# A hybrid decoder layer on one core: the gate projection moved behind f, in native fp32, among the level steps

## What was changed

The gz groups no longer stand between iv and f. They come after f, as native fp32 matmuls from the restored h (no split of the gz weights on ACT and DVE), one group and then two level steps, over all four heads: heads 0 and 1 go on with what is left of their levels, heads 2 and 3 do all of theirs there. The 16 ada steps are spread anew: iv takes five instead of three, gz none instead of four, and each of the four f groups of heads 0 and 1 one instead of one per head. The two `head` steps move to the end of the list. `restore`, and POOL's zeroing of the score buffer, wait for the end of iv.

```diff
     for a in range(NT):
         fill("iv", a)
-        if a in (0, 3, 6):
+        if a in (0, 1, 3, 5, 7):
             ada_step()
-    for r in range(4):
-        split("gz", r)
-    for h in range(HEADS):
-        fill("gz", h, 0)
-        ada_step()
-        fill("gz", h, 1)
 
     steps.append(("restore",))
     pair = lambda hs, ms: [("level", m, h) if m > 1 else ("base", h) for m in ms for h in hs]
-    early = pair((0, 1), (1, 2, 4, 8, 16))
+    lower, upper = pair((0, 1), (1,) + LEVELS), pair((2, 3), (1,) + LEVELS)
     for h in range(HEADS):
-        fill("f", h, 0)
-        if h >= 2:
-            steps += early[:2]
-            early = early[2:]
-        else:
-            ada_step()
-        fill("f", h, 1)
-        if h >= 2:
-            steps += early[:3]
-            early = early[3:]
+        for half in range(2):
+            fill("f", h, half)
+            if h < 2:
+                ada_step()
+            else:
+                steps += lower[:2 + half]
+                lower = lower[2 + half:]
         steps.append(("prep", h))
     while pending:
         ada_step()
-    rest = pair((2, 3), (1,) + LEVELS)
-    first_pair = early + pair((0, 1), (32, 64))
-    for i in range(max(len(rest), len(first_pair))):
-        steps += first_pair[i:i + 1] + rest[i:i + 1]
-        if i == len(first_pair) + 2:
-            steps.append(("head", 0))
-        if i == len(first_pair) + 5:
-            steps.append(("head", 1))
+    rest = []
+    for i in range(len(upper)):
+        rest += lower[i:i + 1] + upper[i:i + 1]
+    for h in range(HEADS):
+        for half in range(2):
+            fill("gz", h, half)
+            steps += rest[:2]
+            rest = rest[2:]
+    steps.append(("head", 0))
+    steps += rest
+    steps.append(("head", 1))
     return steps
...
-SPLIT = ["xr", "yr", "q", "iv", "gz"]
-PIECES = SPLIT + ["f"]
+SPLIT = ["xr", "yr", "q", "iv"]
+WHOLE = ["f", "gz"]
+PIECES = SPLIT + WHOLE
...
             pool.wait_ge(proj_done, GROUPS[("iv", NT - 1, 0)] + 1)
             pool.memset(pbuf.rearrange("p a b -> p (a b)"), 0.0).then_inc(p_zero, 1)
...
-                if name == "f":
+                if name in WHOLE:
                     return mm(out_, ring[n % 2][:, k, c], hT[:, k, t], start=k == 0, stop=k == KD - 1)
```

More of the change, by code:

```diff
@@ L192, in build @@
     win_hi = {n: halves(f"w_{n}_hi", kb, KD, HALF) for n, kb in (("xr", 80), ("yr", 144), ("iv", 112))}
-    win_hi["q"], win_hi["gz"] = win_hi["yr"], win_hi["iv"]
+    win_hi["q"] = win_hi["yr"]
     ring_lo = halves("ring_lo", 0, 2 * KD, HALF)
@@ L548, in _ @@
                 pool.dma_start(ada_half, ada_v[:, :, c:c + 256]).then_inc(ld_ada, 16)
-            pool.wait_ge(proj_done, GROUPS[(SPLIT[-1], HEADS - 1, 1)] + 1)
+            pool.wait_ge(proj_done, GROUPS[("iv", NT - 1, 0)] + 1)
             pool.memset(pbuf.rearrange("p a b -> p (a b)"), 0.0).then_inc(p_zero, 1)
@@ L649, in split_high @@
                         act.wait_ge(ob_ready, CT)
-                    elif name == "gz":
-                        act.wait_ge(proj_done, GROUPS[("iv", NT - 1, 0)] + 1)
                 act.activation(win_hi[name][:, 2 * r:2 * r + 2, :], ring[n % 2][:, 2 * r:2 * r + 2, :], ACT.Copy).then_inc(whi_ready, 1)
@@ L1008, in _ @@
                 elif kind == "restore":
-                    dve.wait_ge(proj_done, GROUPS[(SPLIT[-1], HEADS - 1, 1)] + 1)
+                    dve.wait_ge(proj_done, GROUPS[("iv", NT - 1, 0)] + 1)
                     for k in range(KD):
@@ L1491, in _ @@
                         pe.wait_ge(evac_done, g + len(together) - 3)
-                    if group == (name, 0, 0) and name == "f":
+                    if group == (name, 0, 0) and name in WHOLE:
                         pe.wait_ge(ld_ring[n % 2], 16 * (n // 2 + 1))
@@ L1497, in _ @@
                                 pe.wait_ge(restored, k + 1)
-                            elif k % 2 == 0:
+                            elif name in SPLIT and k % 2 == 0:
                                 pe.wait_ge(wlo_ready, 4 * n + k // 2 + 1)
```

## What the kernel has to compute

```python
mod = jax.nn.silu(c) @ w_ada[l] + b_ada[l]                  # 6 vectors of 1024: the "ada rows"
h = rmsnorm(x, g_pre_mix[l]) * (1.0 + sc1) + sh1
proj = h @ w_in[l]                                          # 1024 x 3072
q, fz, iv, gz, xr, yr = jnp.split(proj, [...])              # each 1024 x 512
f = lb + (1.0 - lb) * jax.nn.sigmoid(fz)
k_in = (1.0 - lb) * jax.nn.sigmoid(-fz)
o_a = hgrn2_chunkwise(silu(q), k_in, iv, log(f))            # 4 heads; S_t = diag(f_t) S_{t-1} + k_t v_t^T, o_t = S_t^T q_t
o_a = rmsnorm(o_a, hgrn_norm_g[l]) * jax.nn.silu(gz)        # gz is first needed here
hr = rg_lru(causal_dwconv(xr, ...), ...)                    # the other branch, done before the heads
o_b = rmsnorm(hr * gelu(yr), rg_norm_g[l])
mix = concatenate([o_a, o_b]) @ w_out[l]
x = x + gt1 * rmsnorm(mix, g_post_mix[l])
h = rmsnorm(x, g_pre_ffn[l]) * (1.0 + sc2) + sh2
y = hier_moe(h, ...)                                        # 32 experts, top 2: the last 700 us of the kernel
return x + gt2 * rmsnorm(y, g_post_ffn[l])
```

## The kernel as it stood

| | before |
|---|---|
| profiled execution | 1281.4 us (span 1279.6) |
| granted TensorE clock, mean | 0.952 |
| PE busy | 1152.9 us, 90% |
| DVE busy | 933.7 us, 73% |
| ACT busy | 685.5 us, 54% |
| POOL busy | 255.8 us, 20% |
| chain that ended last | PE 78%, DVE 12%, DMA 3%, ACT 3% |
| iv ends, split of gz | 274.3 us, matmuls of gz from 277.2 us |
| gz ends, f begins | 325.1 us, 326.8 us |
| f ends | 402.2 us |
| outputs of the first head begin | 464.9 us |

### One profiled run, no edit

One profiled execution on the slowest core, in us unless ns is written; L12 is line 12 of the kernel. 1 busy time (PEld: TensorE's weight loads), 2 busy tenths in 40 slices (PEclk: granted clock), 3 DMA queues, 4 the chain that ended last, 5 costly groups with the idle time before them and its releaser, 6 DMA issues.

```text
span 1279.6 us, 14405 instructions
## 1 busy us (share of the span) xinstructions
PE 1152.9 (90%) x5346; PEld 913.6 (71%) x5346; DVE 933.7 (73%) x970; ACT 685.5 (54%) x631; POOL 255.8 (20%) x185
## 2 busy tenths in 40 slices
PE   4899998999989887999969999999999999999940
PEld 1377765767456876788858888888888888888830
DVE  4847767332577866476669898888888888888838
ACT  3564554121222022233447778778787787777835
POOL 0000000000033420000011332333323333333100
PEclk9899998999999898999879999999999999999985
DMA  9703121333212002222499999999999999999637
GB/s 351 240 1 131 67 99 34 132 132 99 98 34 68 1 2 76 73 83 83 164 363 369 369 386 374 382 375 383 381 367 373 380 377 388 390 382 384 254 119 290
DMA packets 50807, 289.56 MB, mean 226 GB/s; under 512 B 11104, under 2 KB 11344, under 8 KB 38352
## 3 DMA queue, kind: packets, MB, share of 16 engines
q1 hardware_dynamic: 34864, 247.05, 50.5%
q0 software_dynamic: 14720, 37.77, 8.2%
q10 hardware_dynamic: 1184, 4.21, 0.8%
HBM read 280.57 MB, written 25.20 MB: 239 GB/s over the span
## 4 chain that ended last, share of the span: by engine, by line
PE 78%; DVE 12%; DMA 3%; ACT 3%; issue 2%; SPq 0%; POOL 0%; POOLq 0%; DVEq 0%; ACTq 0%
PE banks L1435 21%; PE banks L1437 20%; PE banks L1436 20%; PE banks L1548 4%; PE banks L1467 3%; PE banks L1705 2%; DVE buf L960 1%; PE banks L1414 1%; DMA buf<-in_consts 1%; PE banks L1625 1%; PE banks L1722 1%; DMA buf<-in_w_ada 1%; PE banks L1517 1%; DVE buf L1403 1%; PE banks L1524 1%
## 5 line engine op out<-in xcount | busy, mean ns | idle before, releaser
L1234 DVE TENSOR_TENSOR m_lo<-buf,w_hi 128x2048 fp32r<-128x2048 f32 x192 | 433.7, 2287 | 56.0 <-ACT w_hi L823 56.0
L823 ACT ACTIVATE w_hi<-buf 128x2048 fp32r<-128x2048 f32 x192 | 360.0, 1916 | 2.2 <-PE banks L1437 1.6
L1435 PE MATMUL banks<-w_hi,x_hi 128*128 128x512 f32 x512 | 203.4, 397 | 4.7 <-DVE x_lo L1324 4.7
L1437 PE MATMUL banks<-w_hi,x_lo 128*128 128x512 f32 x512 | 201.1, 393 | 0.0
L1436 PE MATMUL banks<-m_lo,x_hi 128*128 128x512 f32 x512 | 200.4, 391 | 0.0
L1435 PEld LDWEIGHTS banks<-w_hi,x_hi 128*128 128x128 f32 x512 | 97.3, 190 | 24.7 <-DVE x_lo L1324 5.3
L1437 PEld LDWEIGHTS banks<-w_hi,x_lo 128*128 128x128 f32 x512 | 96.7, 189 | 20.6
L1436 PEld LDWEIGHTS banks<-m_lo,x_hi 128*128 128x128 f32 x512 | 96.8, 189 | 19.5
L1435 PE MATMUL banks<-w_hi,g_hi 128*128 128x512 f32 x256 | 103.8, 406 | 1.9 <-DVE g_lo L1328 1.9
L1437 PE MATMUL banks<-h_hi,ring_lo 128*128 128x512 f32 x256 | 101.4, 396 | 0.0
L1437 PE MATMUL banks<-w_hi,g_lo 128*128 128x512 f32 x256 | 101.3, 396 | 0.0
(11 more groups left out here) (269 smaller groups left out, 2091.9 us busy)
## 6 DMA issues: line engine op xcount, KB each, us to landing
buf<-in_w SPq DMA_DIRECT2D x96, 2048.0 KB, 10.4
buf<-in_w_ada POOLq DMA_DIRECT2D x16, 1024.0 KB, 5.8
buf<-in_w_in SPq DMA_DIRECT2D x6, 2048.0 KB, 9.9
buf<-in_w_ada SPq DMA_DIRECT2D x4, 2048.0 KB, 20.9
buf<-y_rows SPq DMA_DIRECT2D x8, 1024.0 KB, 12.1
buf<-in_x_t SPq DMA_DIRECT2D x2, 2048.0 KB, 13.4
buf<-in_w_out SPq DMA_DIRECT2D x2, 2048.0 KB, 8.8
buf<-in_x SPq DMA_DIRECT2D x8, 512.0 KB, 3.3
```

Source lines behind the costliest of these rows:

```text
L823: act.activation(w_hi[:, buf, :], m_raw[s][:, r, :], ACT.Copy).then_inc(hi_ready, 1)
L1234: dve.tensor_tensor(m_lo[s][:, r, :], m_raw[s][:, r, :], as32(w_hi[:, buf, :]), ALU.subtract).then_inc(lo_ready, 1)
L1435: mm(out_, xh, wh, start=first_, stop=False)
L1437: return mm(out_, xl, wh, start=False, stop=last_)
```

## Forecast, written ahead of the run

PE bounds the kernel from iv's end to the first head's outputs; stalls behind bunched ada steps put these near 482, 17 us later, plus one or two for clock: 1301 us, range 1292 to 1309.

## On the chip

Change in run time: +1.2%.

| | before | after |
|---|---|---|
| time, median | 1282.51 us (1281.54 to 1283.28, 4 runs) | 1297.99 us (1296.77 to 1299.18, 4 runs) |
| profiled span | 1279.6 us | 1294.9 us |
| PE busy | 1152.9 us | 1159.3 us |
| DVE busy | 933.7 us | 928.7 us |
| iv ends, f begins | 274.3 us, 326.8 us | 273.5 us, 279.4 us |

The ratio of the times is 1.0123, with a 95% interval of 1.0107 to 1.0139: the kernel became 15.5 us slower. On PE the stretch from the end of iv to the first outputs holds all the work that was moved.

A forecast was written before the change was run, and what follows sets the result against it.

The forecast's parts named there:

- That gz becomes dearer but fills the idle time of the levels: PE, gz after f: eight native groups take 55 us instead of 48.2 with rows, filling 12 us idle in the levels.
- The forecast's own sum of PE's work, 169 us: PE after iv: f 55, gz 55, 28 level steps 50, other about 9; without waits outputs near 444, 21 us early.
- The case that the forecast kept open: Ada chain hides behind f and gz, waits 10 us in all: about 1272 us; chance of faster by over 0.2%: 0.06.
- The chain of ada steps: Ada 13 to 16 on one buffer, 10.55 us apart from 304.7: head 1's prep ends near 345.6, outputs start near 482.
- Idle 8 us before the rows: PE among the f groups of heads 0 and 1: 8 us idle waiting for the rows of the late ada steps.
- The start of f: End of iv: twelfth ada step starts near 276.5, ahead of restore on DVE, so f starts near 282, stalled 5 us.
- What follows 464.9 should only shift: After the first head's outputs: later work only moves by their 17 us delay; clock lost after stalls adds one or two.

## Afterwards

### Why the prediction was right, and where its sizes were off

The forecast was 1301 us, 18 slower than before, and the kernel took 1297.99.

**The main cause is the place of the last four ada steps, not gz.** They stand between the f groups of heads 0 and 1, ahead of head 1's prep on DVE, and none can start before the first three f groups are done. They have one buffer, so each waits for a load that starts only when the last step is through: they started at 303.7, 313.8, 324.1 and 334.6 us, prep of head 1 ended at 344.1, and PE, with its other work done, waited 16.9 us for it. With these four steps moved behind the first four gz groups, their loads issued in that order and nothing else about gz altered, the kernel took 1273.71 us, 24 us less than the changed one and 8 less than before. With the new spread of the ada steps alone, gz left as it was, the old kernel took 1303.8 us instead of 1281.4. The two runs put the new spread of the ada steps at +22 to +24 us and the rest of the change at -8, against +15.5 measured for both. At the start of the first head's outputs, which the clock of the later stages does not touch, the same reads +23.9 for the spread alone, -9.5 with the four steps moved, and +17.0 for the change. The -8 and -9.5 still hold the five ada steps in iv and their wait of 5.4 us for `restore`.

**That gz becomes dearer but fills the idle time of the levels: right.** Forecast was 55 us for eight native groups of 6.87 us in place of 48.2 us of three-product groups and rows, and 80 us with the 14 level steps between them; the groups took 6.87 us (7.06 behind a row), and all of it 80.1. PE had no idle time in it, where the levels had left 12.4 us idle before. From the end of iv to the outputs PE was busy 169.6 of 190.6 us before, 178.2 of 208.4 in the changed kernel, and 173.3 of 181.9 with the last four ada steps among the gz groups. The forecast's own sum of PE's work, 169 us, was short: 4 us against that last kernel, 9 against the changed one with its slow matmuls behind the stalls. The forecast time did not rest on this sum. The case that the forecast kept open, 1272 us with waits of 10 us in all, is close to what the kernel with the four steps moved gave: 8.6 us idle, 1273.71 us.

**The chain of ada steps: right in mechanism and nearly in size.** It was worked out from one pair of ada steps 10.55 us apart. Forecast: second base step at 345.6, PE idle some 17 us ahead of it, outputs at 482. Measured: 344.1, 16.9 us, 481.9. The 1.5 us at the base step are 1.0 from the start of the four (303.7, not 304.7) and 0.7 from their spacing (30.9 us for three gaps, not 31.65). Leaving out the last three loads, with all DVE work kept, cut the wait to 3.1 us and the time to 1285.13 us, so most of it is the unhidden load.

**"Idle 8 us before the rows", the small matmuls that sum an ada step, between the f groups: too much.** It was 3.7 us on DVE and 0.6 on ACT. The f group between the two rows took 8.8 us after the first wait instead of 6.87, and the ada steps came 10.0 us apart instead of 10.55, so PE waited only 0.7 us at the second row: about 2 us of what was counted as waiting was slow work.

**The start of f: too late, and its matmuls too fast.** Forecast was 282 us, after an ada step that starts at 276.5; it started at 274.1 and f at 279.4. Four gaps of the forecast's 10.55 us are 42.2 us; the ada steps of iv took 41.1, as three gaps were 10.0 to 10.2 and the last, set by its row on PE, 10.75. The rest of the 2.4 us is not traced. The stall itself, forecast at 5 us, was 5.4. The three groups took 20.8 us before; the forecast had them end near 304, 22 us after their start, and they took 23.7, on a granted clock of 0.88. The two misses nearly cancelled, by luck: the groups ended at 303.1. With `restore` moved ahead of that ada step they took 20.84 us and the kernel 1292.69.

**"What follows 464.9 should only shift", plus one or two us for the clock: wrong, by 2 to 3 us.** The outputs were 17.0 us late, the first expert 15.3, the end 15.5. In the first 24 us of the mix matmuls the granted clock was 0.93 instead of 0.80, with the same waits. The slow clock of the stalls was already in the 481.9, so nothing was left to add for it; the forecast's sum to the outputs had come out at 482 partly by the misses that cancelled. What makes the clock come out differently in the mix was not tried.

### What to carry to other kernels

When small steps with a single buffer are moved to make room, count them as a chain (load plus work, 10.0 to 10.5 us each here) and look at what stands behind them in the same engine's order; four in a row ahead of the operation that releases the next stage cost more than the filled idle time gave. A move that is good and one that is bad can hide in one diff: undo each by itself before judging either, as the same gz placement was worth -8 us without ada steps among the f groups. And the last small step before a stage that another engine must release needs care too: with two rows and their transfers just ahead of the head step, PE's first state sums waited 6.2 us instead of 1.1.

### What the runs showed of the hardware

Of the clock: after PE had waited 5.4 us, the matmuls of the first three f groups took 23.7 us at a mean granted clock of 0.88, and the matmul records of f and gz in the kernel after run from 592 to 1194 ns; after a wait of 0.9 us the same took 20.84 us at 1.00. The f group after a wait of 3.0 us took 8.8 us instead of 6.87. In the chain of the kernel before, after a wait of 3.0 us ahead of gz, the matmuls start 0.43 us apart at first and then 0.23:

```profile
278.41 0.43 PE banks L1437
278.83 0.43 PE banks L1435
...
282.00 0.23 PE banks L1437
282.24 0.23 PE banks L1435
```

The Trainium skill, page "TensorE: Matmul & The Clock Gate", section "What's actually happening", says that the clock has two states for such a kernel, 1.2 and 2.4 GHz, and that "the default state is throttled, and activity releases the throttle". These traces agree: fp32r matmuls of 512 columns follow one another 0.43 us apart after the wait, in the lower state, and 0.23 us apart later, in the higher.

Of native fp32: 8 matmuls of a group (two records each in the trace) take 6.87 us at full clock, 0.859 us each, where the three products take 3 x 0.227 = 0.68 us. The Trainium skill, page "FP8 and Floating Point Precision", section "TensorE Precision Notes", gives true fp32 four passes through the array. By that a pass takes 0.215 us here, an estimate (0.859 / 4), a little less than the 0.227 us of a matmul of the split form. Measured, the native form takes 1.26 times the three products, not 4/3.

Of DVE beside POOL: the DVE operation that starts an ada step takes 0.35 us, but 1.20 us where it started at 334.62 while POOL ran the update below; it ended at 335.8, just after POOL's. The instructions of POOL in time, kernel after:

```profile
333.31 2.35 POOL L553 TENSOR_TENSOR buf<-buf,buf 128x1024 f32<-128x1024 f32 x1
```

The Trainium skill, page "SBUF — State Buffer", section "SBUF: two separate sides", calls the port pair shared by the two engines an exclusive lock. A DVE operation takes part in it in a two-port mode, or with two inputs in SBUF against a GpSimd operation that reads SBUF; the one that starts first holds the pair for its whole instruction, and the other waits. The trace agrees here, with 0.85 us on the path, though it does not show the mode of that DVE operation. A DVE operation with two inputs shows the same: it takes 1.21 us with POOL idle, and 2.35 us beside a POOL update that ends at 350.40:

```profile
345.15 1.21 DVE L1067 TENSOR_TENSOR buf<-buf,buf 128x1024 f32<-128x1024 f32 x1
...
349.14 2.35 DVE L1067 TENSOR_TENSOR buf<-buf,buf 128x1024 f32<-128x1024 f32 x1
```

```profile
348.04 2.36 POOL L553 TENSOR_TENSOR buf<-buf,buf 128x1024 f32<-128x1024 f32 x1 [12.39 <-PE banks L1541]
```

No run here was made to test it.
